# Adding weight transfers of the down projection in 1 MB instead of 512 KB

## The diff under test

One adding transfer now covers a whole group of two units: three transfers per sum in place of six, of 1 MB, 1 MB and 768 KB. It is issued when VectorE has read the second unit of the group (`2 * g + 1`). The two waits of ScalarE count 16 per transfer group in place of 32. The bytes and their places are the same.

```diff
@@ -399,9 +399,9 @@ def down_w_hi
             elif buffer == "chain":
-                eng.wait_ge(chain_added[u // 2], 32 * (3 * l + turn - 1))
+                eng.wait_ge(chain_added[u // 2], 16 * (3 * l + turn - 1))
             else:
-                eng.wait_ge(side_added[u // 2], 32 * (l + 1))
+                eng.wait_ge(side_added[u // 2], 16 * (l + 1))
@@ -871,10 +871,17 @@ def down_sums
-                    for u in range(6):
-                        pool.wait_ge(dw_lo, W_NS * l + UNIT_NO[6 * (2 if pos == 6 else pos - 1) + u])
-                        pool.dma_start(w_buffer(buffer, u), down_rows(l, u, odd, half), accum_op=ALU.add
-                                       ).then_inc({"chain": chain_added, "side": side_added}[buffer][u // 2], 16)
+                    for g, (k0, n) in enumerate(GROUPS_K):
+                        pool.wait_ge(dw_lo, W_NS * l + UNIT_NO[6 * (2 if pos == 6 else pos - 1) + 2 * g + 1])
+                        if buffer == "side":
+                            to = side[:, k0:k0 + n, :]
+                        elif g == 2:
+                            to = chain_rest[:, :, :]
+                        else:
+                            to = raw[:, 2 * g:2 * g + 2, :].rearrange("p u (k m) -> p (u k) m", m=S)
+                        rows_of = downs[l][:, 2 * k0 + odd:2 * (k0 + n):2, half * S:(half + 1) * S]
+                        pool.dma_start(to, rows_of, accum_op=ALU.add
+                                       ).then_inc({"chain": chain_added, "side": side_added}[buffer][g], 16)
```

## The program it belongs to

```python
def swiglu_ffn(h, w_gate, w_up, w_down):
    return (jax.nn.silu(h @ w_gate) * (h @ w_up)) @ w_down
# per layer i: x = x + mixer(rms_norm(x)); x = x + swiglu_ffn(rms_norm(x), ...)
# h: (512, 1024), w_gate and w_up: (1024, 2816), w_down: (2816, 1024)
```

## Baseline

| what | value |
|---|---|
| time, median of 3 runs | 1038.25 us (1037.4 to 1038.45) |
| profiled execution: its time, its span | 1037.72 us, 1035.9 us |
| TensorE matmul busy | 1027.4 us (99%) |
| VectorE, ScalarE, GpSimd busy | 862.5, 551.2, 242.4 us |
| software DMA queue (the adding transfers are on it) | 12736 packets, 24.93 MB, 13.1% of 16 engines |
| issue to landing, adding transfers into `raw`, `side` (512 KB) | 8.4, 6.3 us |
| issue to landing, plain loads by SyncE into `side`, `hid` (512 KB) | 9.1, 12.5 us |

### Profiler output for the unedited kernel

The page is one execution under the profiler, slowest core; times in us unless marked ns, Lnnn a source line. Parts: engine busy times, 40 slices in busy tenths (PEclk is TensorE's granted clock), DMA queues, the critical chain, the costliest instruction groups (busy, mean ns, idle before and its releaser), DMA issues.

```text
span 1035.9 us, 17347 instructions
## 1 busy us (share of the span) xinstructions
PE 1027.4 (99%) x6098; PEld 894.2 (86%) x6098; DVE 862.5 (83%) x1265; ACT 551.2 (53%) x819; POOL 242.4 (23%) x229
## 2 busy tenths in 40 slices
PE   9999999999999999999999999999999999999997
PEld 7888888999999999878778766789999999998886
DVE  5755659999999999898876677589999999999986
ACT  7312226745454455555566777456445445466574
POOL 6000001132232332332000257112233232322400
PEclk9999999999999999999999999999999999999999
DMA  7333342223323236979336421022323323279792
GB/s 207 106 97 107 95 122 82 82 83 120 117 85 121 86 116 155 216 162 247 100 133 142 103 70 53 22 82 82 122 93 109 119 84 121 94 176 227 164 224 81
DMA packets 121997, 124.55 MB, mean 120 GB/s; under 512 B 4841, under 2 KB 98209, under 8 KB 121953
## 3 DMA queue, kind: packets, MB, share of 16 engines
q1 hardware_dynamic: 109184, 99.04, 30.7%
q0 software_dynamic: 12736, 24.93, 13.1%
q10 hardware_dynamic: 32, 0.01, 0.0%
HBM read 117.67 MB, written 2.10 MB: 116 GB/s over the span
## 4 chain that ended last, share of the span: by engine, by line
PE 51%; DVE 6%; DMA 3%; ACT 1%; issue 0%; SPq 0%; DVEq 0%; ACTq 0%
PE ps L541 8%; PE ps L543 8%; PE ps L542 8%; PE ps L2028 4%; PE ps L2030 4%; PE ps L2029 4%; PE ps L2182 3%; DVE wgt L415 2%; PE ps L1946 2%; PE ps L1965 2%; PE ps L2243 2%; PE ps L2259 2%; DMA hid<-in_ffn_w_down 2%; DMA chain_rest<-in_ffn_w_down 1%; DVE x_sum L431 1%; PE ps L1949 1%
## 5 line engine op out<-in xcount | busy, mean ns | idle before, releaser
L543 PE MATMUL ps<-x_op,op_w_lo 128*128 128x256 f32 x896 | 253.5, 283 | 0.0
L541 PE MATMUL ps<-x_op,op_w_hi 128*128 128x256 f32 x896 | 253.4, 283 | 0.0
L542 PE MATMUL ps<-x_op,op_w_hi 128*128 128x256 f32 x896 | 253.3, 283 | 0.0
L541 PEld LDWEIGHTS ps<-x_op,op_w_hi 128*128 128x128 f32 x896 | 171.3, 191 | 1.2 <-issue 1.1
L543 PEld LDWEIGHTS ps<-x_op,op_w_lo 128*128 128x128 f32 x896 | 171.4, 191 | 0.0
L542 PEld LDWEIGHTS ps<-x_op,op_w_hi 128*128 128x128 f32 x896 | 171.3, 191 | 0.1
L833 POOL TENSOR_TENSOR w_sum<-pair_raw 128x512 f32<-128x512 f32 x42 | 54.8, 1305 | 488.9 <-DMA pair_raw<-in_ffn_w_gate 233.3
L691 ACT ACTIVATE op_w_hi<-w_sum 128x1536 fp32r<-128x1536 f32 x88 | 93.0, 1060 | 76.6 <-PE ps L543 75.0
L697 DVE TENSOR_TENSOR op_w_lo<-w_sum,op_w_hi 128x1536 fp32r<-128x1536 f32 x88 | 113.9, 1294 | 0.0
L691 ACT ACTIVATE op_w_hi<-pair_raw 128x512 fp32r<-128x512 f32 x88 | 74.1, 842 | 34.4 <-PE ps L543 32.9
L697 DVE TENSOR_TENSOR op_w_lo<-pair_raw,op_w_hi 128x512 fp32r<-128x512 f32 x88 | 90.3, 1026 | 0.0
(11 more groups left out here) (275 smaller groups left out, 2217.5 us busy)
## 6 DMA issues: line engine op xcount, KB each, us to landing
pair_raw<-in_ffn_w_gate SPq DMA_DIRECT2D x22, 1024.0 KB, 5.2
pair_raw<-in_ffn_w_up SPq DMA_DIRECT2D x22, 1024.0 KB, 5.2
raw<-in_conv_w_in SPq DMA_DIRECT2D x24, 512.0 KB, 3.7
raw<-in_ffn_w_down POOLq DMA_DIRECT2D x24, 512.0 KB, 8.4
side<-in_ffn_w_down SPq DMA_DIRECT2D x10, 512.0 KB, 9.1
side<-in_ffn_w_down POOLq DMA_DIRECT2D x10, 512.0 KB, 6.3
hid<-in_ffn_w_down SPq DMA_DIRECT2D x10, 512.0 KB, 12.5
raw<-in_conv_w_out SPq DMA_DIRECT2D x8, 512.0 KB, 3.5
```

The source lines that it names most:

```text
L541: nc.tensor.matmul(acc, wh, xh, start=first, stop=False)
L542: nc.tensor.matmul(acc, wh, xl, start=False, stop=False)
L543: return nc.tensor.matmul(acc, wl, xh, start=False, stop=last)
```

## Measured

New time over old: 1.0042, so close to no change.

The changed kernel takes 1042.08 us (1041.91 to 1042.66, 6 runs), the kernel before in the same comparison 1037.68 us (1036.8 to 1038.45, 6 runs): 4.4 us slower, a ratio of 1.0042 with a 95% interval of 1.0032 to 1.0052. The profiled execution has a span of 1040.3 us, against 1035.9.

What follows compares the result with a forecast made beforehand. TensorE was taken as the bound, busy 1027.4 of 1035.9 us. Gain at most 0.4 us, loss 0 to 2 us in the first down projection and nothing elsewhere gave 1038.7 us, range 1036.5 to 1041.5.

Steps and rivals of the forecast that it cites:

- lean: Whole kernel: likeliest no measurable difference, otherwise rather slower, as merged pairs land 1 to 2 us later; 0.20 for over 0.2% slower.
- GpSimd's time: GpSimd's issues of adding transfers: 48 become 24, saving 10 to 15 us on a mostly idle engine, so no gain.
- The place: First down projection, where ScalarE waits 12.1 us for down weights: any loss, 0 to 2 us, was put there.
- the size of the term: First down projection: each merged pair lands about 1 to 2 us later, costing 0 to 2 us.
- nothing elsewhere: Outside the first down projection: no loss, as the trace shows no ScalarE wait for these bytes in the second.
- gain at most 0.4 us: TensorE in the whole span: its only wait on split down weights, 0.4 us, is all that could be won.
- The other side: First down projection: fewer, larger transfers land earlier and hidden stalls go, about 1035.5 us; faster by over 0.2% got chance 0.12.

## Review

### Why the prediction was wrong

**The outcome.** No measurable difference was forecast, with a lean to slower (1038.7 us, 1036.5 to 1041.5). The kernel became slower by 4.4 us, to 1042.08 us, outside the range.

**What held.** GpSimd's time was no gain: it fell by 25 us (10 to 15 us had been estimated) and the kernel became slower. The direction of the lean was right and so was its reason: the first half of each merged pair starts later. The second half is issued at the same moment as before (427.48 against 427.53 us in one place), so nothing is won by that. The place was right for the larger part: 3.15 of the 4.4 us are lost in the first down projection, where the kernel before already waited for down weights.

**The main cause.** Each down projection needs four sums of weight blocks; each was made by six adding transfers that GpSimd issued and is now made by three, one for each pair. A merged transfer may only be issued when VectorE has read the old content of both units that it covers, so the first 512 KB of a pair start later: by 3.7 us for the first pair of the first sum (406.38 against 402.71 us), by 1.7 to 2.2 us for the other five pairs of the first two sums. During the first sum the queue of the adding transfers stands idle for part of that time: from 406 to 410 us it moves 113 packets in place of 245. By 420.9 us it has moved 2.05 MB in place of 2.38, and this shortfall is carried into the second sum, which lands late. With the old transfers of 512 KB kept and only their issue moved to the second unit's release, the kernel took 1043.4 us against 1037.99 of before: the loss is there without any merging. With the last of the four sums merged, whose release doesn't change, it took 1037.84 against 1037.66 us (ratio 1.0002, 0.9993 to 1.0012): size alone costs nothing that could be measured.

**The step that failed: the size of the term.** The prediction put the later landing at 1 to 2 us and the loss in the first projection at 0 to 2 us. Measured, ScalarE could begin on the second pair of the second sum 2.7 us later (442.13 against 439.44 us) and on the last one 2.5 us later; TensorE stood for 2.0 us at 442 and 1.3 us at 481 us, and the first projection lost 3.15 us. Two things were left out. The first pair of the first sum starts 3.7 us later and not 1 to 2, and its delay isn't absorbed before the second sum begins. And the adding transfers share the DMA engines with six plain loads that SyncE starts in the same stretch: in the changed kernel the adding queue moves 130 GB/s from 428 to 437 us, and 203 GB/s with these loads held back. An estimate from these figures: the queue is 0.30 MB behind at 427.5 us and 0.40 MB at 437 us, which is 1.5 to 2.0 us at 203 GB/s, inside what was forecast, and 2.3 to 3.1 us at 130. With the plain loads held back until the second pair of the second sum had landed, and the merged transfers kept, the kernel took 1036.21 us, faster than before, and TensorE's waits for down weights were gone. How much of this gain belongs to the later release isn't shown, as the kernel before wasn't run with the same hold. The Trainium skill, page "DMA: Bandwidth & Descriptors", section "Queues, rings and completion order", says that each DMA engine serves the queues that have work for it in turn, packet by packet. The packet counts of the changed kernel agree: 388 of the adding queue and 379 of the plain loads from 434 to 440 us.

**A second step that failed: "nothing elsewhere".** The second down projection was said to show no wait of ScalarE for down weights, and all 12.1 us of such waits were put into the first. Only part of the trace had been read: the second has one, 0.6 us for `chain_rest`, and in the first 6.9 us were waits for plain loads. After the change the second projection lost 1.2 us. The absence of a wait in a trace, or a short one, didn't show how much slack was left.

**A third: "gain at most 0.4 us".** TensorE's one visible wait of 0.4 us was taken as all that could be won in the down projections. With the plain loads held back the first projection ended 1.5 us earlier than in the kernel before (518.79 against 520.30 us, one execution each). The kernel before shows TensorE idle for 0.7 us in all from 403 to 518 us, the kernel with the hold for none. So the rows of waits seem to have understated what late weights cost; where the rest of the 1.5 us lies wasn't settled.

**The other side.** It was said that fewer, larger transfers might land earlier. They didn't: with transfers of 512 KB issued from the same moment on, the second pair of the second sum reached ScalarE at 441.93 us, merged at 442.13 us. The Trainium skill, page "DMA: Bandwidth & Descriptors", section "Rules for kernel authors", advises to coalesce many small transfers into one large one; here the transfers were already 512 KB, and this trace shows no faster landing at 1 MB.

**What stays open.** With the first sum alone merged the kernel took 1039.33 us against 1037.99 (ratio 1.0014, 1.0004 to 1.0024), where its delay had been expected to be absorbed. The profiled execution, the shortest of the ten, shows the shortfall (3.25 MB moved by 427.5 us, 3.54 before) and a landing 0.7 to 0.9 us later, but not where 1.3 us are lost.

### What to carry to other kernels

Before transfers are merged, ask when each half could have started: a merged transfer starts with the last of its conditions, and where the queue is idle at that moment the waiting is lost bandwidth. The idle time can lie well ahead of the stall: here the queue fell behind at 406 us and TensorE stood at 442. Read which plain loads run while the queue catches up, and try holding those that aren't needed yet; here that took the merged kernel from 1042.08 to 1036.21 us. Slack is not read from the absence of a wait; compare when the data landed with when its consumer would have taken it.

### What the runs showed of the hardware

GpSimd's issue of an adding transfer grows little with its size here: 0.89 us for 256 KB and 1.21 for 512 KB before the change, 1.26 for 768 KB and 1.34 for 1 MB in the changed kernel, where 1.8 us had been estimated for 1 MB. These are usual values; where the last sum alone was merged, its transfers, issued back to back, took 1.65 to 2.22 us for 1 MB. In the changed kernel adding transfers alone kept the DMA engines at a busy share of about 1.1 and moved 195 to 208 GB/s (418 to 424 us, in stretches of 3 us), while adding and plain transfers together moved 246 to 263 GB/s from 433 to 445 us.
